# One decoder layer: the short convolution worked out by GpSimd, mask products behind the key products, and query blocks at every eighth slot of the expert loop

**Trace summary.** The page is one execution under the profiler, slowest core; times in us unless marked ns, Lnnn a source line. Parts: engine busy times, 40 slices in busy tenths (PEclk is TensorE's granted clock), DMA queues, the critical chain, the costliest instruction groups (busy, mean ns, idle before and its releaser), DMA issues.

```text
span 1168.8 us, 11138 instructions
## 1 busy us (share of the span) xinstructions
PE 973.9 (83%) x3288; PEld 495.3 (42%) x3288; DVE 717.0 (61%) x1782; ACT 415.9 (36%) x1120; POOL 378.4 (32%) x410
## 2 busy tenths in 40 slices
PE   5948998940999999999999988787787877777787
PEld 2514686720666785545544533233222222222222
DVE  1205587785705478766676688888884554444544
ACT  2101131300114034554455554434434334434343
POOL 0470105074020023334333433333333333333330
PEclk9968899975999999999999999989999999999999
DMA  9814214342674379999999999999999999999994
GB/s 371 350 54 151 80 73 184 111 161 65 260 288 182 145 276 399 404 422 422 421 421 421 421 421 421 422 422 421 421 422 420 423 421 421 422 421 421 422 422 185
DMA packets 52497, 380.06 MB, mean 325 GB/s; under 512 B 7139, under 2 KB 7315, under 8 KB 11094
## 3 DMA queue, kind: packets, MB, share of 16 engines
q0 software_dynamic: 46016, 312.90, 65.4%
q1 hardware_dynamic: 6134, 66.11, 14.5%
q10 hardware_dynamic: 288, 0.35, 0.1%
HBM read 377.75 MB, written 1.59 MB: 325 GB/s over the span
## 4 chain that ended last, share of the span: by engine, by line
PE 41%; DMA 36%; DVE 6%; another core or an unknown queue 6%; issue 5%; ACT 5%; POOL 0%; SPq 0%; DVEq 0%; ACTq 0%; POOLq 0%
DMA big<-peer_uv,oT 27%; PE twoD L958 8%; PE twoA L593 8%; PE twoD L960 7%; DMA r<-peer_uv,oT 7%; PE twoA L897 4%; PE twoD L831 3%; DMA big<-weight_rows 2%; DVE big L1842 2%; PE twoD L819 1%; PE twoA L730 1%; PE twoA L513 1%; ACT big L1281 1%; ACT L1276 1%
## 5 line engine op out<-in xcount | busy, mean ns | idle before, releaser
L1072 POOL DMA_INDIRECT big<-peer_uv,oT x259 | 245.4, 948 | 481.5 <-PE twoD L960 368.4
L958 PE MATMUL twoD<-big 128*128 128x512 f32 x518 | 287.6, 638 | 93.7 <-ACT big L1281 93.1
L960 PE MATMUL twoD<-big 128*128 128x512 f32 x518 | 269.8, 603 | 0.0
L1842 DVE CUSTOM_DVE_ANT_0 big<-big,twoA 128x1024 f32<-128x1024 f32 x146 | 178.2, 1221 | 144.2 <-DMA big<-peer_uv,oT 143.1
L1276 ACT ACTIVATE oT<-oT,wsel 128x1 f32<-128x1 f32 x288 | 84.5, 293 | 322.1 <-DVE oT L1842 318.6
L958 PEld LDWEIGHTS twoD<-big 128*128 128x128 f32 x518 | 86.1, 193 | 265.0 <-ACT big L1281 223.5
L1842 DVE CUSTOM_DVE_ANT_0 big<-big,twoD 128x1024 f32<-128x1024 f32 x113 | 137.9, 1220 | 69.2 <-DMA big<-peer_uv,oT 67.4
L960 PEld LDWEIGHTS twoD<-big 128*128 128x128 f32 x518 | 100.4, 194 | 127.8 <-issue 127.8
L593 PE MATMUL twoA<-hT,big 128*128 128x288 f32 x448 | 120.9, 426 | 6.2 <-issue 6.2
L1281 ACT ACTIVATE big<-ctab,oT 128x128 f32<-128x128 f32 x288 | 115.6, 401 | 9.5
L593 PEld LDWEIGHTS twoA<-hT,big 128*128 128x128 f32 x448 | 87.8, 199 | 35.0 <-issue 11.3
(11 more groups left out here) (340 smaller groups left out, 1056.9 us busy)
## 6 DMA issues: line engine op xcount, KB each, us to landing
big<-weight_rows SPq DMA_DIRECT2D x24, 2048.0 KB
big<-weight_rows SPq DMA_DIRECT2D x8, 1024.0 KB, 4.8
big<-peer_uv,oT POOLq DMA_INDIRECT x259
r<-weight_rows SPq DMA_DIRECT2D x1, 2048.0 KB, 12.0
big<-weight_rows SPq DMA_DIRECT2D x1, 1312.0 KB
xT<-token_rows SPq DMA_DIRECT2D x1, 1152.0 KB, 8.0
out_y_prompt<-r SPq DMA_DIRECT2D x2, 512.0 KB, 7.9
r<-key_rows,key_at POOLq DMA_INDIRECT x40
```

Of the source, the lines that this page charges most:

```text
L958: pe.matmul(acc[0][:, :], diag[j % NDG], row[:, 0:512], start=(s == 0), stop=(s == SLOTS[t] - 1), skip_group_check=True)
L960: mm = pe.matmul(acc[1][:, :], diag[j % NDG], row[:, 512:D], start=(s == 0), stop=(s == SLOTS[t] - 1), skip_group_check=True)
L1072: pool.indirect_dma_start(pairs[home[i]], None, peer_uv, bass.IndirectOffsetOnAxis(ap=eidx[:, t, s:s + 1], axis=0)).then_inc(row_in[home[i ...
L1842: dve.tensor_tensor_reduce(out=row, in0=row, in1=h2tok[t][:, :], scale=1.0, scalar=0.0, op0=ALU.mult, op1=ALU.add, accum_out=dots[:, t, s: ...
```

**Timings so far.**

- time, median of 3 runs: 1168.18 us (1168.04 to 1169.07)
- time of the profiled execution: 1170.61 us
- its span: 1168.8 us
- PE busy: 973.9 us (83%)
- VectorE busy: 717.0 us (61%)
- ScalarE busy: 415.9 us (36%)
- GpSimd busy: 378.4 us (32%), 410 instructions
- DMA over the span: 380.06 MB, mean 325 GB/s

**Computes.**

```python
z = einsum('btd,dp->btp', h, w_in)        # conv x_in, B, C | q, k, v | indexer | two gates
# branch A: short gated convolution
u = c_gate * xin
full = concatenate([past, u])             # past: 2 rows of state (zeros for the prompt)
y = conv_w[2] * full[2:2+t] + conv_w[0] * full[0:t] + conv_w[1] * full[1:1+t]
y_a = (b_gate * y) @ w_conv_out
# branch B: an indexer scores all keys, the best 64 (prompt) or 256 (sample) are attended
sel = top_k(where(pos_k <= pos_q, sum_h(wi * relu(qi . ki)), -1e30), topk)
attn = softmax(q . k[sel] / 8) @ v[sel]   # sample: 1024 past keys in pages and 4 new ones
x = x + gate1 * ((sigmoid(g_a) * y_a + sigmoid(g_b) * (attn @ w_attn_out)) @ w_out)
# PEER: per token 8 heads x 16 experts out of 16384
q = h2 @ w_q                              # 2048 columns, 16 blocks of 128
s = q . sub_keys                          # two sides; top 16 of each, then top 16 of 256 sums
y = sum over 128 experts of softmax(top_s) * gelu(u_tab[e] . h2) * v_tab[e]
x = x + gate2 * y
```

**Patch.** Four things are changed.

- The convolution goes from VectorE to GpSimd, with the same operations, but for the two fused multiply-adds of each tap sum, which become a multiply into the no longer needed C gate and an add. GpSimd works it out behind the gathers of the keys of sequences 5 and 6 and ahead of those of 0 to 3 and 7.
- In the sample scores the key products come first and open the banks, for both groups of sequences; TensorE then waits for the mask, and the mask products of both groups close the banks.
- In the expert loop, query block 4 is no longer ahead of the loop. Blocks 4 to 15 stand at every eighth slot from slot 2 instead of blocks 5 to 15 at every sixth from slot 4; the score units, the late work (from slot 93 instead of 67), the copy of the rest of h2 (slot 123 instead of 100) and the growth of the ring (slots 60 and 92 instead of 50 and 74) move along. Routing takes two steps per slot for the first eight units instead of the first four.
- The eight filler matmuls (keep_busy) ahead of the loop are gone.

```diff
--- before.py
+++ after.py
@@ -212,7 +212,7 @@
 
         WSLOT = DC * 512
         NW = 2
-        ALL_ROWS, RING = 11, ((0, 7), (50, 9), (74, 11))
+        ALL_ROWS, RING = 11, ((0, 7), (60, 9), (92, 11))
         RESIDUAL = 278
         HEAD = PTOP
         ROUNDS = sum(SLOTS)
@@ -389,7 +389,7 @@
         adarow_ready, mod_ready, qk_ready, co_ready = (
             sem("adarow_ready"), sem("mod_ready"), sem("qk_ready"), sem("co_ready"))
         a_full, a_free, d_full, d_free = sem("a_full"), sem("a_free"), sem("d_full"), sem("d_free")
-        act_seq, dve_seq = sem("act_seq"), sem("dve_seq")
+        act_seq, dve_seq, pool_seq = sem("act_seq"), sem("dve_seq"), sem("pool_seq")
         consts_ready = sem("consts_ready")
         sq_ready, squares_added, sd_ready, h_ready = (
             sem("sq_ready"), sem("squares_added"), sem("sd_ready"), sem("h_ready"))
@@ -451,18 +451,18 @@
         first_slot = [sum(SLOTS[0:t]) + HEAD * h for t, h, _ in units]
         CONV_FILL = (7, 1)
         SUB_ORDER = (0, 2, 1, 3)
-        BLOCKS_FIRST = (2, 3, 0, 1, 4)
-        BLOCK_AT = {4 + 6 * n: 5 + n for n in range(11)}
-        SCORE_AT = {5 + 12 * n: 2 + n for n in range(6)}
-        LATE = list(range(67, 67 + 2 * 15, 2))
-        H2_COPY, H2_REST = 60, 100
+        BLOCKS_FIRST = (2, 3, 0, 1)
+        BLOCK_AT = {2 + 8 * n: 4 + n for n in range(12)}
+        SCORE_AT = {11 + 16 * n: 2 + n for n in range(6)}
+        LATE = list(range(93, 93 + 2 * 15, 2))
+        H2_COPY, H2_REST = 60, 123
         ROUTE_STEPS = 16
         SCORED = [0, 0] + [j + 2 for j in SCORE_AT] + [LATE[k] + 2 for k in range(4, 9)]
         ROUTE_PLAN, ROUTED_AT = [], [0]
         left = ROUTE_STEPS
         for i in range(ROUNDS):
             n, unit = 0, len(ROUTED_AT)
-            while unit < len(units) and i >= SCORED[unit] and n < (2 if unit < 4 else 1):
+            while unit < len(units) and i >= SCORED[unit] and n < (2 if unit < PH else 1):
                 n, left = n + 1, left - 1
                 if not left:
                     ROUTED_AT.append(i)
@@ -733,17 +733,11 @@
 
             conv_out(CONV_FILL[0])
 
-            pe.wait_ge(mbS_ready, 1)
             def sample_scores(G):
 
                 ring = (V, A)[G]
                 sbank = [ring.open(pe) for _ in range(3)]
                 logit_bank[2, G] = sbank
-                for half in range(2):
-                    pe.matmul(sbank[half][:, :], rep_bf[:, G * P:(G + 1) * P], mbS[:, 512 * half:512 * half + 512], start=True,
-                              stop=False, skip_group_check=True)
-                pe.matmul(sbank[2][:, 0:NSM], rep_bf[:, G * P:(G + 1) * P], mbS[:, PAST:NKEY], start=True, stop=False,
-                          skip_group_check=True)
                 for half in range(2):
                     for b4 in range(4):
                         bb = 4 * G + b4
@@ -751,8 +745,17 @@
                             pe.wait_ge(k_landed[bb], 16 * NPG)
                         at16 = sbank[half][32 * b4:32 * b4 + 32, :].rearrange("r (e g s) -> r e g s", e=4, g=NPG)
                         keys = keys_of(bb).rearrange("d (g e s) -> d e g s", g=NPG, e=NPG)[:, 4 * half:4 * half + 4]
-                        pe.matmul(at16, Qs[:, bb * 32:(bb + 1) * 32], keys, start=False, stop=(b4 == 3), skip_group_check=True)
-                mm = pe.matmul(sbank[2][:, 0:NSM], Qs[:, G * P:(G + 1) * P], kT[:, SEQ:TOK], start=False, stop=True,
+                        pe.matmul(at16, Qs[:, bb * 32:(bb + 1) * 32], keys, start=True, stop=False, skip_group_check=True)
+                pe.matmul(sbank[2][:, 0:NSM], Qs[:, G * P:(G + 1) * P], kT[:, SEQ:TOK], start=True, stop=False,
+                          skip_group_check=True)
+
+            def sample_mask(G):
+
+                ring, sbank = (V, A)[G], logit_bank[2, G]
+                for half in range(2):
+                    pe.matmul(sbank[half][:, :], rep_bf[:, G * P:(G + 1) * P], mbS[:, 512 * half:512 * half + 512], start=False,
+                              stop=True, skip_group_check=True)
+                mm = pe.matmul(sbank[2][:, 0:NSM], rep_bf[:, G * P:(G + 1) * P], mbS[:, PAST:NKEY], start=False, stop=True,
                                skip_group_check=True)
                 ring.close(mm, 3)
                 scored.append((ring.full, ring.n))
@@ -791,6 +794,9 @@
 
             sample_scores(0)
             sample_scores(1)
+            pe.wait_ge(mbS_ready, 1)
+            sample_mask(0)
+            sample_mask(1)
             conv_out(CONV_FILL[1])
             conv_held.append((bankA[(A.n - 1) % 4], A.n))
             turn_probs(0)
@@ -932,7 +938,6 @@
                         mm = pe.transpose(b[0:ROWS[t], q * P:(q + 1) * P], xT[:, 4 * half + q, COLS[t]:COLS[t] + ROWS[t]], ident)
                     A.close(mm)
 
-            keep_busy(A, 4)
             for j, (t, s) in enumerate(slots):
                 acc = bankD[2 * (t % 2):2 * (t % 2) + 2]
                 if j in BLOCK_AT:
@@ -1041,6 +1046,31 @@
             pool.wait_ge(*scored[0])
             fetch_keys(5)
             fetch_keys(6)
+            L = Lane(pool, pool_seq)
+
+            def conv(c):
+
+                pool.wait_ge(conv_in, 9 + c)
+                L.tell(pool.tensor_tensor(uP[:, c, 2:SEQ + 2], bufX[:, c, 0:SEQ], bufC[:, c, 0:SEQ], ALU.mult), wait=False)
+                L.tell(pool.tensor_copy(uS[:, c, :, 0:2], stateT[:, c, :].rearrange("p (b j) -> p b j", j=2)), wait=False)
+                L.tell(pool.tensor_tensor(uS[:, c, :, 2:6], bufX[:, c, SEQ:TOK].rearrange("p (b s) -> p b s", s=NS),
+                          bufC[:, c, SEQ:TOK].rearrange("p (b s) -> p b s", s=NS), ALU.mult))
+                L.tell(pool.tensor_copy(tails[:, c, 0:2], uP[:, c, SEQ:SEQ + 2]), wait=False)
+                L.tell(pool.tensor_copy(tails[:, c, 2:18].rearrange("p (b j) -> p b j", j=2), uS[:, c, :, 4:6]), wait=False)
+                for u, y, n in ((uP[:, c], bufX[:, c, 0:SEQ], SEQ), (uS[:, c], bufX[:, c, SEQ:TOK].rearrange("p (b s) -> p b s", s=NS), NS)):
+                    tap = [u[:, j:j + n] if n == SEQ else u[:, :, j:j + n] for j in range(3)]
+                    wc = [smallT[:, 64 + 4 * j + c:65 + 4 * j + c] for j in range(3)]
+                    L.tell(pool.tensor_scalar(y, tap[2], wc[2], None, ALU.mult))
+                    more = bufC[:, c, 0:SEQ] if n == SEQ else bufC[:, c, SEQ:TOK].rearrange("p (b s) -> p b s", s=NS)
+                    for j in range(2):
+                        L.tell(pool.tensor_scalar(more, tap[j], wc[j], None, ALU.mult))
+                        L.tell(pool.tensor_tensor(y, y, more, ALU.add))
+                L.tell(pool.tensor_tensor(aT[:, c, :], bufB[:, c, :], bufX[:, c, :], ALU.mult))
+
+            for c in range(CC):
+                conv(c)
+            pool.sem_inc(tail_ready, 1)
+            pool.sem_inc(a_ready, 1)
             pool.wait_ge(*attended[0])
             for b in range(KB):
                 fetch_keys(b)
@@ -1293,7 +1323,7 @@
             L.tell(act.activation(std_row, b[:, 0:24], ACT.Copy), std_turned)
             act.sem_inc(a_free, 1)
             L.tell(act.activation(nmax[:, 0:1], ident[:, 0:1], ACT.Exp))
-            for j in BLOCKS_FIRST[:-1]:
+            for j in BLOCKS_FIRST:
                 copy_query(j, P if j < 2 else 0, TOK)
                 if j == 3:
                     copy_scores()
@@ -1320,8 +1350,6 @@
                 if j in EXP_AT:
                     exps(EXP_AT[j])
                 weigh(j)
-                if j == 0:
-                    copy_query(BLOCKS_FIRST[-1], 0, TOK)
                 if j - 1 in BLOCK_AT:
                     copy_query(BLOCK_AT[j - 1], 0, TOK)
                 if j - 1 in SCORE_AT:
@@ -1394,25 +1422,6 @@
             L.tell(dve.tensor_reduce(gsm[:, :, :].rearrange("p a b -> p (a b)"), pair_of[:, 16:32], AX, ALU.add))
             L.tell(ts(index_at[:, 16:32], gsm[:, :, :].rearrange("p a b -> p (a b)"), cv["low64"][:, 0:1], None, ALU.add), page_rows_ready)
             L.tell(dve.memset(stat[:, 0:30], 1.0))
-            def conv(c):
-
-                dve.wait_ge(conv_in, 9 + c)
-                L.tell(tt(uP[:, c, 2:SEQ + 2], bufX[:, c, 0:SEQ], bufC[:, c, 0:SEQ], ALU.mult), wait=False)
-                L.tell(cp(uS[:, c, :, 0:2], stateT[:, c, :].rearrange("p (b j) -> p b j", j=2)), wait=False)
-                L.tell(tt(uS[:, c, :, 2:6], bufX[:, c, SEQ:TOK].rearrange("p (b s) -> p b s", s=NS),
-                          bufC[:, c, SEQ:TOK].rearrange("p (b s) -> p b s", s=NS), ALU.mult))
-                L.tell(cp(tails[:, c, 0:2], uP[:, c, SEQ:SEQ + 2]), wait=False)
-                L.tell(cp(tails[:, c, 2:18].rearrange("p (b j) -> p b j", j=2), uS[:, c, :, 4:6]), wait=False)
-                for u, y, n in ((uP[:, c], bufX[:, c, 0:SEQ], SEQ), (uS[:, c], bufX[:, c, SEQ:TOK].rearrange("p (b s) -> p b s", s=NS), NS)):
-                    tap = [u[:, j:j + n] if n == SEQ else u[:, :, j:j + n] for j in range(3)]
```

(16 more changed lines are left out.)

**After the run.** Change in run time: +1.0%.

The changed kernel takes 1180.07 us (median of 7 runs, 1177.20 to 1182.65), the kernel before 1168.21 us beside it. The ratio is 1.0101, interval 1.0087 to 1.0115: about 11.9 us slower. The forecast was 1165.4 us, within 1157 to 1175.

The account below looks back on a forecast made before the run. The prediction took saturated DMA engines to bound the expert loop, so the first gather's start counts, set by TensorE's chain before it. The terms -0.3 - 3 + 1 - 0.5 = -2.8 us gave 1165.4 us, range 1157 to 1175.

Parts of the forecast that it names:

- the loop at -0.5 us: Expert loop: with saturated DMA engines, dropping fillers and query block 4 only lets the eighth gather join a full queue; -0.5 us.
- The way to slower that was named: Ahead of the loop: shifted gathers catch TensorE and ScalarE with less fetched, stall grows 6 us, 1174 us; slower overall 0.34.
- The long wait of TensorE ahead of the loop: TensorE's 41.57 us wait for ScalarE during key gathers: moves along, length stays near 42 us; -3 us, give or take 7.
- the estimated 28 to 57 us: Convolution on GpSimd, ahead of the remaining key gathers: two to four times VectorE's 14.2 us, gathers start 0 to 30 us later.
- the small item of -0.3 us at the attention output: TensorE's chain before the first expert gather: 14 us of convolution leaving VectorE gain about 0.3 us at the attention output.
- Mask products last: Sample scores: the first maximum waits until both groups are scored, so the second ends about 1 us later; +1 us.
- The prediction's own terms, 353.4 + 1.8: Sample scores: both groups scored at about 353.4 us, then both maxima take 1.8 us.

**Why the prediction was wrong.**

**Main cause of the outcome.** The change moves the query blocks of TensorE to every eighth slot and the growth of the ring of expert rows to slots 60 and 92. The new places are where query weights lie, and a row may land there only when the last block on those weights is done. These are blocks 11 and 15, now at slots 58 and 90. GpSimd issues the gathers in order and a ring's length ahead of TensorE: had the ring not grown, row 60 could have been asked for when slot 53 was done, row 92 when slot 83 was done. Now each had to wait for the block. GpSimd stood for 13.8 and 17.3 us and issued nothing else meanwhile; the queue of rows ran dry and, against 422 GB/s, 8.3 and 8.5 us of full DMA rate were lost. With the growth at slots 66 and 100 instead, and all the rest of the change kept, the kernel took 1167.01 us instead of 1180.07. With the kernel before and its growth two slots behind its own blocks it took 1186.24 us instead of 1168.46. Both directions show the cause.

**The step that failed: the loop at -0.5 us.** The prediction argued that the DMA engines are saturated in the loop, so its schedule could move the time by next to nothing. The loop measured +13.1 us from the first to the last gather (722.7 us instead of 709.6). The argument was half true: with the growth behind the blocks the new schedule won 1.5 us at most in this loop (708.1 us against 709.6 from the first to the last gather), but saturated DMA engines did not guard it against a loss. The queue stays full only as long as GpSimd issues, and the prediction didn't ask what each gather waits for. The condition stands in the kernel, a few lines outside the diff, ahead of each gather:

```python
                if before[i] is not None:
                    pool.wait_ge(v_used, before[i] + 1)
                elif home[i] in (5, 6):
                    pool.wait_ge(*released[group("peerq")])
                elif home[i] in (7, 8):
                    pool.wait_ge(*released[group("peerq", 2)])
                elif home[i] in (9, 10):
                    pool.wait_ge(*released[group("peerq", 3)])
```

Rows whose place comes into use for the first time wait for query weights: places 7 and 8 for the third group of them (blocks 8 to 11), places 9 and 10 for the fourth (blocks 12 to 15). Before, the growth slots 50 and 74 lay ten slots behind blocks 11 and 15 (40 and 64), more than the 7 and 9 rows of the ring; after, two slots behind. This could be counted without a chip: for the gather to lose nothing, the growth must not come before the block's slot plus the ring's length up to then, which gives 65 and 99 (66 and 100 were run).

**The way to slower that was named** was a longer stall of instructions ahead of the loop, 1174 us. It didn't happen, and the real one isn't in the text at all. So the range, 1157 to 1175, was too narrow on that side, with 5 us missing.

**The long wait of TensorE ahead of the loop, predicted at -3 us, give or take 7.** What the sum needed of it held. GpSimd's convolution took 36.1 us (201.60 to 237.68), within the estimated 28 to 57 us. The key gathers behind it began at 238.58 instead of 232.41, and TensorE's wait moved along, though its unbroken piece, forecast to stay near 42 us, was 28 to 40 us. From 225 to 300 us TensorE is idle for 40.0 to 41.2 us in the three kernels with the convolution on GpSimd and for 42.6 to 43.7 in the three with it on VectorE, so the wait also weighs some 3 us less. With the convolution alone moved, the kernel took 1166.28 us, ratio 0.9975 (0.9959 to 0.9992), that is -2.9 us with an interval of 0.9 to 4.8 (-2.2 between the medians). This contains the small item of -0.3 us at the attention output, which nothing measured by itself. With an allowance of 7 us either way, such closeness to -3 is in part luck. And the reason that the prediction gave for the wait, that ScalarE lacks instructions while GpSimd issues gathers, was not shown (last section).

**Mask products last, predicted at +1 us.** From the start of the sample scores to the first product with the values it takes 353.48 - 341.16 = 12.32 us in the changed kernel; it took 359.21 - 348.15 = 11.06 us before. That is +1.26 us (12.32 in the other trace with this order too, 10.83 to 11.07 in the other three without), for the reason given: VectorE's first maximum waits until both groups are scored. (The prediction's own terms, 353.4 + 1.8 against 353.81 us, give 1.4 rather than 1.) The timeline of VectorE in the changed kernel has the two back to back, 1.80 us from start to start instead of 2.75:

```profile
346.27 1.39 DVE L1600 TENSOR_REDUCE stat<-twoD 128x1 f32<-128x512 f32 x3 [29.86 <-PE twoD L758]
...
348.07 1.39 DVE L1600 TENSOR_REDUCE stat<-twoA 128x1 f32<-128x512 f32 x3
```

The first maximum starts 5.11 us after the scores began (346.27 - 341.16), where it was 2.91 us (351.06 - 348.15). The mask was complete at 314.0 us in the changed kernel and at 316.7 us before, 27 and 31 us ahead of the scores, so waiting for it later won nothing. This was read from traces and had no run of its own.

**The sum without the collision.** With the growth at slots 66 and 100, the rest of the change takes the time from 1168.46 to 1167.01 us, ratio 0.999 (0.998 to 0.9999), so -1.2 us where -2.8 was forecast. Convolution -2.9, loop schedule -1.5 and mask +1.3 would add up to -3.1; the intervals are wide enough for the difference, and it wasn't resolved further. The three items of 3 us and less that could be measured came out near their forecasts; the wait at the ring's growth, worth 13 us, was not among the items.

**What to carry to other kernels.**

When an engine issues transfers in order and a ring's length ahead, each of its waits counts from the slot where the transfer is due, not from the slot that it serves. Whoever moves the work that frees a buffer must recompute that distance (here: slot of the last block on the weights, plus the rows of the ring), even where the stage is bound by DMA and everything in it seems to have room. In this loop at full DMA rate a looser schedule won 1.5 us at most, while the two stretches with an empty queue cost 13 us in the changed kernel and 18 in the one before with the early growth.

**What the runs showed of the hardware.**

In all six kernels TensorE stood still for 28 to 42 us in one piece while GpSimd issued the last of 40 key gathers back to back, at 1.25 us each, although the DMA engines had much time left (65 GB/s in the tenth slice before, 54 in the changed kernel). The waits are put down to ScalarE's copies, which themselves wait for something outside the profile, or to "issue". In the changed kernel, TensorE's wait and the last of the key gathers:

```profile
287.46 0.94 POOL L1024 DMA_INDIRECT r<-key_rows,key_at  x1 [0.30 <-issue]
```

```profile
292.74 1.88 PE L523 MATMUL twoA<-ctab,r 128*128 128x9 f32 x8 [39.92 <-issue]
```

From the start of the last gather to TensorE's return it is 5.3 us here and 8.1 to 8.4 us in the five others, whether the last gather starts at 277 or at 287 us. It would fit that the engines lack instructions meanwhile, as their fetches wait behind the gathers. But no run spaced the gathers out, and the traces don't bear it out: the profile has the packets that carry instructions as queues of their own (q8 and q14, 26 and 34 packets in the changed kernel), and none of them falls within the wait. From 248 to 300 us these are all the queues that moved anything (packets, MB, share of 16 engines):

```profile
q1 hardware_dynamic: 288, 3.15, 16.4%
q0 software_dynamic: 1080, 2.19, 14.6%
```

In the other five traces, too, no such packet moves between the start of the wait and TensorE's return. If the profile holds all of them, it wasn't a late fetch that ended the wait. The cause stays open. The Trainium skill (Runtime: NRT & Kernel Launch, Instruction fetch mechanics) has each engine's sequencer fetch the next block of instructions by its own DMA queue while it executes the current one, at a cost that is "mostly hidden". No run here shows what a fetch costs.

The same arithmetic on the two engines, first on GpSimd in the changed kernel:

```profile
201.60 0.74 POOL L1054 TENSOR_TENSOR r<-r 128x256 f32<-128x256 f32 x1
...
203.05 0.94 POOL L1063 TENSOR_SCALAR r<-r,fronts 128x256 f32<-128x256 f32 x1
```

and on VectorE before:

```profile
216.93 0.35 DVE L1409 TENSOR_SCALAR r<-r,fronts 128x256 f32<-128x256 f32 x1
```

The product of two tiles takes 0.74 us against 0.43 (VectorE, 216.14 us), 1.7 times as long; the product with a column of scalars 0.94 against 0.35, 2.7 times. In all, 36.1 us against 14.2, of which the unfused adds are a part. The Trainium skill (GPSIMD Engine Reference, Engine selection) puts GpSimd at about half of VectorE's speed with two inputs, which agrees roughly, and near line rate with one, which these rows don't bear out for a product with a scalar column.
